# Pieces of equal distance side by side: a new order of the score steps in the light heads of a hybrid decoder block

## The chip, the cores and the metric

One Trainium2 chip, all 8 cores, one program launched once. Cores 2b and 2b + 1 share batch element b. Each of them computes half of the output rows, every second block of 128 positions, and nothing is exchanged between cores. The time is device microseconds of the slowest core, the median of several executions.

## The reference, cut to what matters

```python
BATCH, SEQ, D_MODEL, N_HEADS_A, HEAD_DIM_A = 4, 4096, 1024, 8, 64
h = rms_norm(x, norm_g)
q, k, v, z_a, u, vb, z_b, g_a, g_b = split(h @ w_in)
# branch A: causal differential attention with ALiBi
s = einsum('bqhmd,bkhmd->bhmqk', q, k) * 64 ** -0.5      # two maps m per head
s = s - slopes[h] * dist;  s = where(dist >= 0, s, -1e30) # slopes[h] = 2 ** -(h + 1)
p = softmax(s);  a = p[m=0] - lam * p[m=1];  o = a @ v    # v: 128 wide per head
y_a = rms_norm(o, subln_g) * (1 - lam_init) * silu(z_a)
# branch B: gMLP gating over chunks of 128 positions
y_b = gelu(u) * (tril(w_s) @ layer_norm(gelu(vb)) + b_s) * silu(z_b)
merged = sigmoid(g_a) * (y_a @ w_a) + sigmoid(g_b) * (y_b @ w_b)
out = rms_norm(x + merged @ w_out, final_g)
```

## The kernel before

A core holds 16 own query blocks and all 32 key blocks of its batch element: 16 at the positions of its own queries (`which` = 0) and 16 of the other core's (`which` = 1). A slope makes distant keys vanish, so a head looks back only `WINDOW[h]` blocks of each kind: 2, 3, 5, 9, then 16 for heads 0 to 7. Heads run in the order 7, 6, ..., 0, one pass p each.

The kernel has three parts. First x is normalized and transposed and head 7 is projected. Then come the eight attention passes. Last come the remaining projections, gating and output products. The change touches the attention passes of heads 2, 1 and 0, which are p = 5, 6, 7.

**Steps.** Own query blocks are taken in four groups G of four blocks. `head_steps(h)` lists the steps of a head. A step fills up to 512 score columns for each of the two maps, in four of the eight PSUM banks (two alternate). It consists of pieces `(j, which, c0, c1, i_d, off)`: keys of block j of kind `which` against query columns c0 to c1 of the group, stored at column `off` of the step. Before the change, a piece is one key block against all of the group's query blocks that see it, and pieces of less than four blocks are packed into steps by `fill`.

For each step the engines do this:

- TensorE, `qk`: two matmuls per piece (map m uses rows 64m to 64m + 63 of the array). The scores of step n wait until the exponentials of step n − 2 are done.
- ScalarE, L904: exponentials of both maps in one ACTIVATE per segment. The bias of the segment holds the ALiBi term: it depends on the distance of the blocks, so `segments` cuts a step wherever the bias column changes. The grain `GRAIN[h]` is the stretch of queries that shares one reference distance: 128 columns for heads 0 and 1, 256 for head 2, 512 for the others. For `which` = 1 the block at the diagonal has a third kind of column (`kind` 2), because on one of the two cores it is wholly masked. That column then holds −30000.
- GpSimd, L596: one multiplication with a triangle for each piece that begins on the own diagonal.
- TensorE, `pv`: per query block and map one 128 × 129 matmul into an accumulator region. The eight regions of a group lie in three banks (3, 3 and 2 regions). Blocks without a triangle come first, waiting for the exponentials. Those with one come last, waiting for GpSimd.
- VectorE, `output`: when a bank has its last product in the group (`LAST_IN`), the rest of the seven pieces of `finalize` of the previous group is done and then the bank is copied out (L1017). The next group's products into that bank wait for the copy. The pieces of `finalize` (L1029 to L1047) are otherwise strewn in, two after each pair of steps.

**Projection between.** While pass p runs, TensorE also computes the projections K, Q and V of head p + 1, 20 units of 8 quanta (a quantum is one matmul of 512 columns, or four of 128 for V), and in pass 7 nine units of z_a. All units go through one PSUM bank, so a unit begins only when VectorE has cast the last one (L1007, L1010, L1003). Steps are taken in pairs. `quanta_of(p)` is a planner: a dynamic program over assumed costs that says how many quanta stand before (`mid`) and after (`after`) the products of each pair. Its costs depend on exponentials (`segments`), masks and columns, so it plans anew for a changed list of steps. The program order of TensorE is

```python
            for i, (p, pair, before, mid, after) in enumerate(PAIRS):
                if i + 1 < len(PAIRS):
                    for n in PAIRS[i + 1][1]:
                        qk(n)
                early = 1 if group_ends_inside(pair) else 0
                for n in pair[:early]:
                    pv(n)
                for k in range(before, mid):
                    quantum(p + 1, k)
                for n in pair[early:]:
                    pv(n)
                for k in range(mid, after):
                    quantum(p + 1, k)
```

VectorE's order has the same skeleton with `proj_evict` for finished units and `output` for steps. GpSimd also issues eight weight transfers (L558) in the first steps of pass 7, one after each step's masks.

Of the kernel before, what the change touches and what calls it, by code (L numbers as in the profile page):

```python
# [44 lines left out]
def fill(pieces):  # L45

    bins = []
    for x in sorted(pieces, key=lambda x: x[2] - x[3]):
        for b in bins:
            if sum(y[3] - y[2] for y in b) + x[3] - x[2] <= 512:  # L50
                b.append(x)
                break
        else:
            bins.append([x])
    return bins


def head_steps(h):

    W = WINDOW[h]
    steps = []
    for G in range(4):
        s0 = 4 * G
        narrow = [[], []]
        wide, masked = [], []
        for j in range(max(0, s0 - (W - 1)), s0 + 4):
            lo = max(s0, j)
            hi = min(s0 + 3, j + W - 1)  # L70
            if hi < lo:
                continue
            for which in range(2):
                x = (j, which, (lo - s0) * 128, (hi - s0 + 1) * 128, j - s0 if j >= s0 else -1)
                if hi - lo < 3:
                    narrow[which].append(x)
                elif j == s0:
                    masked.append([x])
                else:
                    wide.append([x])  # L80
        own, oth = fill(narrow[0]), fill(narrow[1])
        both = []
        for b in list(own):
            for c in list(oth):
                if sum(x[3] - x[2] for x in b + c) <= 512:
                    own.remove(b)
                    oth.remove(c)
                    both.append(b + c)
                    break
# [19 lines left out]
def segments(h, step):  # L109
# [5 lines left out]
    for j, which, c0, c1, i_d, off in pieces:  # L115
        cuts = {c0, c1} | set(range(c0 - c0 % g + g, c1, g))
        if which and i_d >= 0:
            cuts |= {min(c0 + 128, c1)}
        cuts = sorted(cuts)
        for a, b in zip(cuts, cuts[1:]):  # L120
            block = 4 * G + -(-b // g) * g // 128 - 1
            kind = 2 if which and i_d >= 0 and a < c0 + 128 else which
            out.append((off + a - c0, off + b - c0, bias_column(h, kind, block - j)))
# [3 lines left out]
def masked_pieces(step):  # L127

    return [x for x in step[1] if not x[1] and x[4] >= 0]
# [1167 lines left out]
```

## Time and profile before

| what | value |
|---|---|
| median of 3 runs | 1219.71 us (1219.59 to 1221.6) |
| the profiled execution | 1220.09 us |
| its span, slowest core (core 4) | 1219.0 us (cores 1211.4 to 1219.0) |
| granted TensorE clock, mean by core | 0.991 to 0.993 |
| TensorE busy | 1142.0 us, 94% |
| ScalarE busy | 678.5 us, 56% |
| VectorE busy | 558.4 us, 46% |
| GpSimd busy | 141.3 us, 12% |
| exponentials, L904 | 696, mean 754 ns |

The share of an engine is the time in which at least one of its instructions runs. The span runs from the first to the last instruction of the core, and what the time has above it lies around the program. In a timeline row, "x8" is a merged run of instructions of one line, the first number its start, the second its length from first start to last end, and a bracket is idle time before it with what ended it. A matmul's own length in the profile holds its way through the array, so the pace of a burst is read from the start of the next group and not from its end. A window row gives its stretch and length, then busy time and count of PE (TensorE matmul), PEld (its weight loads), DVE (VectorE), ACT (ScalarE) and POOL (GpSimd), then the granted clock as a share of full speed, the DMA share and GB/s. A row of the list of waits gives who waited for whom, the total in us, how many times, and the longest. A few per cent of matmul records are missing: a run of "x7" of eight is such a case.

### The profile page before, as it was taken

How to read it: one execution, taken by the hardware profiler on the slowest of the kernel's cores; microseconds unless marked ns; L12 is line 12 of the kernel's file. 1: busy time of each engine (PE TensorE's matmuls, PEld its weight loads, DVE VectorE, ACT ScalarE, POOL GpSimd, SP SyncE). 2: the span in 40 equal slices, each digit the busy share in tenths (PEclk: the TensorE clock that was granted, in tenths of full speed). 3: DMA queues.
4: the chain of work that ended last, by engine and by line, in shares of the span. 5: the costliest groups of instructions: out<-in, count | busy, mean ns of one | idle time of the engine just before them, and what ended most of it. 6: DMA issues, size and time to landing. Idle time of an engine off the chain costs nothing.

```text
span 1219.0 us, 26671 instructions; the slowest of 8 cores (1211.4 to 1219.0 us)
## 1 busy us (share of the span) xinstructions
PE 1142.0 (94%) x9770; PEld 675.9 (55%) x9886; DVE 558.4 (46%) x1016; ACT 678.5 (56%) x1133; POOL 141.3 (12%) x187
## 2 busy tenths in 40 slices
PE   1888999999999999999999889999999999999997
PEld 1554676676576576685757534445554444444443
DVE  3783325335235334335454779513476221233377
ACT  4777887888888887777664723533332111111153
POOL 1012102103102102112121600200000010101000
PEclk9999999999999999999999989999999999999999
DMA  8973000003000004002000912432363050725024
GB/s 244 300 155 53 1 3 2 1 2 53 1 2 2 1 2 53 2 3 35 3 1 2 124 16 35 63 42 36 83 126 53 1 70 1 180 28 70 1 104 173
DMA packets 69389, 64.84 MB, mean 53 GB/s; under 512 B 6032, under 2 KB 58640, under 8 KB 69264
## 3 DMA queue, kind: packets, MB, share of 16 engines
q0 software_dynamic: 52000, 25.43, 16.4%
q1 hardware_dynamic: 17264, 37.70, 9.5%
q8 instruction: 84, 1.38, 0.5%
q14 instruction: 41, 0.34, 0.1%
HBM read 80.16 MB, written 8.39 MB: 73 GB/s over the span
## 4 chain that ended last, share of the span: by engine, by line
PE 85%; DVE 5%; issue 4%; ACT 2%; SPq 2%; DMA 1%; DVEq 0%; ACTq 0%
PE psall L765 30%; PE psall L706 13%; PE psall L664 12%; PE psall L670 9%; PE psall L687 9%; PE psall L782 5%; PE psall L833 5%; ACT sb_P L904 2%; DMA sb_xt<-x 1%; SPq L509 1%; PE psall L643 1%; DVE sb_fin L1044 1%; DVE sb_xs L991 1%; DVE sb_ss_all L1047 1%; PE psall L798 1%
## 5 line engine op out<-in xcount | busy, mean ns | idle before, releaser
L904 ACT ACTIVATE sb_P<-psall,sb_bias 128x256 bf16<-128x256 f32 (+3 forms) x696 | 467.1, 754 | 136.8 <-PE psall L687 136.1
L765 PE MATMUL psall<-sb_hT_own,sb_wh 128*128 128x512 bf16 x1181 | 276.8, 379 | 1.4
L706 PE MATMUL psall<-sb_V,sb_P 128*128 128x129 bf16 x3192 | 219.0, 220 | 4.2 <-DVE sb_fo L1017 3.2
L706 PEld LDWEIGHTS psall<-sb_V,sb_P 128*128 128x128 bf16 x3192 | 194.3, 98 | 42.6 <-issue 14.9
L765 PEld LDWEIGHTS psall<-sb_hT_own,sb_wh 128*128 128x128 bf16 x1208 | 116.3, 98 | 131.4
L936 ACT ACTIVATE sb_tA<-psall 128x512 bf16<-128x512 f32 x96 | 57.3, 597 | 219.4 <-PE psall L765 219.3
L596 POOL TENSOR_TENSOR sb_P<-sb_P,sb_trim 128x256 bf16<-128x256 bf16 x128 | 89.5, 712 | 499.2 <-ACT sb_P L904 499.1
L687 PE MATMUL psall<-sb_QT,sb_KT 64*128 64x512 bf16 (+3 forms) x1060 | 134.5, 328 | 8.3 <-ACT sb_P L904 6.2
L664 PE MATMUL psall<-sb_hT_own,sb_wqkv 128*128 128x512 bf16 x473 | 122.1, 389 | 6.9 <-issue 4.4
L1010 DVE CAST sb_V<-psall 128x512 bf16<-128x512 f32 x56 | 38.7, 692 | 149.1 <-PE psall L670 148.8
L687 PEld LDWEIGHTS psall<-sb_QT,sb_KT 64*128 64x128 bf16 x1060 | 46.1, 93 | 58.7 <-issue 31.2
L1007 DVE CAST sb_KT<-psall 128x512 bf16<-128x512 f32 x56 | 38.7, 691 | 86.4 <-PE psall L664 86.2
L664 PEld LDWEIGHTS psall<-sb_hT_own,sb_wqkv 128*128 128x128 bf16 x512 | 44.5, 100 | 60.7 <-issue 23.3
L670 PE MATMUL psall<-sb_wqkv,sb_hT_own 128*128 128x128 bf16 x1024 | 65.8, 219 | 1.3 <-DVE sb_V L1010 1.1
L670 PE MATMUL psall<-sb_wqkv,sb_hT_oth 128*128 128x128 bf16 x1024 | 64.0, 219 | 1.4 <-DVE sb_V L1010 1.2
L670 PEld LDWEIGHTS psall<-sb_wqkv,sb_hT_own 128*128 128x128 bf16 x1024 | 57.6, 98 | 12.4 <-issue 12.4
L664 PE MATMUL psall<-sb_hT_oth,sb_wqkv 128*128 128x512 bf16 x233 | 60.3, 387 | 3.8 <-issue 2.4
L670 PEld LDWEIGHTS psall<-sb_wqkv,sb_hT_oth 128*128 128x128 bf16 x1024 | 57.5, 98 | 9.9 <-issue 9.6
L1184 DVE TENSOR_TENSOR sb_Z<-sb_tA,psall 128x512 bf16<-128x512 bf16 x32 | 22.0, 687 | 87.7 <-ACT sb_tA L936 87.7
L765 PE MATMUL psall<-sb_YB,sb_wh 128*128 128x512 bf16 x251 | 60.0, 379 | 0.3
L765 PE MATMUL psall<-sb_YA,sb_wh 128*128 128x512 bf16 x249 | 59.8, 379 | 0.4
L782 PE MATMUL psall<-sb_wh,sb_hT_own 128*128 128x512 bf16 x251 | 56.8, 387 | 0.3
(125 smaller groups left out, 992.2 us busy)
## 6 DMA issues: line engine op xcount, KB each, us to landing
sb_xt<-x SPq DMA_DIRECT2D x32, 512.0 KB, 9.2
sb_wh<-w_in POOLq DMA_DIRECT2D x24, 512.0 KB, 10.6
sb_wqkv<-w_in POOLq DMA_DIRECT2D x11, 512.0 KB, 8.2
sb_o_n<-x SPq DMA_DIRECT2D x8, 512.0 KB, 10.7
sb_YA<-x SPq DMA_DIRECT2D x8, 512.0 KB, 9.2
out<-sb_o_n SPq DMA_DIRECT2D x16, 256.0 KB, 2.1
out<-sb_YA SPq DMA_DIRECT2D x16, 256.0 KB, 2.1
sb_wh<-w_a POOLq DMA_DIRECT2D x4, 512.0 KB, 6.4
```

The source lines that it names most:

```text
L596: e.tensor_tensor(out=blk, in0=blk, in1=trim[:, :].unsqueeze(1).to_broadcast([128, 2, 128]), op=ALU.mult).then_inc(s_mask, 1)
L664: mm = e.matmul(bank(b), lhsT=wt[:, q, w0:w0 + 128], rhs=ht[:, q, lo:lo + 512], start=(q == 0), stop=(q == 7))
L670: mm = e.matmul(bank(b)[:, b4 * 128:(b4 + 1) * 128], lhsT=ht[:, dc, lb * 128:(lb + 1) * 128], rhs=wV[wi][:, dc, w0:w0 + 128], start=(dc == ...
L687: mm = e.matmul(S[:, off:off + c1 - c0], lhsT=KT[p % 2][64 * m:64 * m + 64, bi * 128:(bi + 1) * 128], rhs=QT[p % 2][64 * m:64 * m + 64, G ...
L706: mm = e.matmul(reg, lhsT=P[n % NP][:, m, a:a + 128], rhs=V[p % 2][:, NOWN * which + j, 0:VW], start=first, stop=False, skip_group_check=True)
L765: mm = e.matmul(bank(b), lhsT=wt[:, dc, c4 * 128:(c4 + 1) * 128], rhs=srcT[:, dc, tg * 512:(tg + 1) * 512], start=(dc == 0), stop=(dc == 7))
L782: mm = e.matmul(bank(b), lhsT=hT_own[:, dc, s * 128:(s + 1) * 128], rhs=WB[hf][:, dc, :], start=(dc == 0), stop=(dc == 7))
L833: mm = e.matmul(bank(b), lhsT=MT[:, ec, s * 128:(s + 1) * 128], rhs=WB[hf][:, ec, :], start=(ec == 0), stop=(ec == 7))
L904: ex = e.activation(out=P[n % NP][:, :, a:b], in_=S[:, :, a:b], func=AF.Exp, scale=0.125, bias=bias[:, col:col + 1])
L936: e.activation(out=tA[a % 2][:], in_=bank(b), func=func).then_inc(s_empty[b], 1)
L1007: e.tensor_copy(out=dst[p % 2][:, lo:lo + 512], in_=bank(b)).then_inc(s_pev, 1)
L1010: e.tensor_copy(out=V[p % 2][:, vg * 4:(vg + 1) * 4, 0:128], in_=bank(b).rearrange("p (b e) -> p b e", b=4)).then_inc(s_pev, 1)
```

## The change

Heads 3 to 7 (`GRAIN` 512) keep their steps; the old code for them is now `wide_steps`. Heads 0, 1 and 2 get `near_steps`. There a piece is one key block against at most one grain of queries. Pieces are collected in lots of one kind and one distance between the last query block of the grain and the key block, so that all pieces of a lot have the same bias column, and `fill` packs whole lots into steps. `segments` joins neighbouring stretches that have the same column. Steps with triangles come first in a group.

By the two versions of the functions, for p = 5, 6 and 7: the steps stay 35, 23 and 16, and their columns 17920, 11520 and 7936. The exponentials go from 92, 90 and 62 to 48, 24 and 16, the pieces from 56, 44 and 38 to 92, 90 and 62. There are 16 triangles in each pass; in passes 6 and 7 they stood on nearly every second step, in ones and twos, and now stand in fours on the first step of each group. The plan of quanta changes in passes 5 and 6, not in 7. The last step that touches an accumulator bank changes at five places. In pass 5, groups 1 to 3, the third bank is now finished one step before the group's end (step 13 instead of 14, 23 instead of 24, 33 instead of 34). In pass 7, group 0, the first bank is finished in step 3 instead of 1. `output` therefore asks for the latest of the three banks.

```diff
-def fill(pieces):
+def width(pieces):
+    return sum(x[3] - x[2] for x in pieces)
+
+
+def fill(lots):
     bins = []
-    for x in sorted(pieces, key=lambda x: x[2] - x[3]):
+    for lot in sorted(lots, key=lambda lot: -width(lot)):
         for b in bins:
-            if sum(y[3] - y[2] for y in b) + x[3] - x[2] <= 512:
-                b.append(x)
+            if width(b) + width(lot) <= 512:
+                b.extend(lot)
                 break
         else:
-            bins.append([x])
+            bins.append(list(lot))
     return bins

+PLAIN, TRIANGLE, PARITY, GONE = range(4)
...
+def near_steps(h, G):
+    W, s0, g = WINDOW[h], 4 * G, GRAIN[h] // 128
+    lots = {}
+    for first in range(s0, s0 + 4, g):
+        for j in range(max(0, first - (W - 1)), first + g):
+            for which in range(2):
+                lo, hi = max(first, j), min(first + g - 1, j + W - 1)
+                dj = first + g - 1 - j
+                if lo == j and which:
+                    lots.setdefault((1, dj, GONE), []).append(
+                        (j, which, (lo - s0) * 128, (lo - s0 + 1) * 128, GONE))
+                    lo += 1
+                if lo <= hi:
+                    lots.setdefault((which, dj, PLAIN), []).append(
+                        (j, which, (lo - s0) * 128, (hi - s0 + 1) * 128, TRIANGLE if lo == j else PLAIN))
+    return sorted(fill([lots[k] for k in sorted(lots)]), key=lambda b: -sum(x[4] == TRIANGLE for x in b))

 def head_steps(h):
...
-        for b in wide + masked + sorted(own + oth + both, key=lambda b: min(x[2] for x in b)):
+        for b in wide_steps(h, G) if GRAIN[h] == 512 else near_steps(h, G):

 def segments(h, step):
...
-            out.append((off + a - c0, off + b - c0, bias_column(h, kind, block - j)))
+            col = bias_column(h, kind, block - j)
+            if out and out[-1][2] == col:
+                out[-1] = (out[-1][0], off + b - c0, col)
+            else:
+                out.append((off + a - c0, off + b - c0, col))

-                if LAST_IN[g, 2] == n:
+                if max(LAST_IN[g, ob] for ob in range(3)) == n:
                     piece[0], piece[1] = 0, g
```

## Rows read from the trace of the kernel before

**Rows 1.** Page of the profile, part 1: busy time, share and instructions.
```profile
PE 1142.0 (94%) x9770; PEld 675.9 (55%) x9886; DVE 558.4 (46%) x1016; ACT 678.5 (56%) x1133; POOL 141.3 (12%) x187
```

**Rows 2.** Windows, the three stretches of heads 2, 1 and 0.
```profile
545.40:610.00 64.60, 62.38 (x746) 44.03 (x752) 32.64 (x59) 45.72 (x92) 12.32 (x18) 1.00 0.13 18
610.00:670.50 60.50, 54.89 (x623) 37.25 (x627) 32.03 (x59) 33.99 (x90) 11.89 (x16) 1.00 0.01 2
670.50:712.00 41.50, 32.13 (x301) 19.39 (x304) 30.48 (x56) 23.36 (x62) 19.21 (x24) 0.96 0.84 102
```

**Rows 3.** List of TensorE's waits, 555 to 715 us.
```profile
PE psall L706 <- DVE sb_fo L1017: 3.2, 8, 0.9
...
PE psall L687 <- ACT sb_P L904: 1.2, 3, 0.5
...
PE psall L643 <- ACT sb_P L904: 1.1, 1, 1.1
...
PE psall L664 <- ACT sb_P L904: 0.5, 1, 0.5
```

**Rows 4.** Timeline, exponentials of 1024 and of 256 elements.
```profile
308.22 2.12 ACT L904 ACTIVATE sb_P<-psall,sb_bias 128x1024 bf16<-128x1024 f32 x2 [0.56 <-PE psall L687]
...
617.19 3.02 ACT L904 ACTIVATE sb_P<-psall,sb_bias 128x256 bf16<-128x256 f32 x8 [1.52 <-PE psall L687]
```

**Rows 5.** Timeline, bursts of scores and what starts next.
```profile
571.91 0.60 PE L687 MATMUL psall<-sb_QT,sb_KT 64*128 64x512 bf16 x4
...
572.44 0.63 PE L706 MATMUL psall<-sb_V,sb_P 128*128 128x129 bf16 x8
...
677.92 0.61 PE L687 MATMUL psall<-sb_QT,sb_KT 64*128 64x256 bf16 x10
...
678.47 1.90 PE L643 MATMUL psall<-sb_hT_own,sb_wqkv 128*128 128x512 bf16 x8
```

**Rows 6.** Timeline, projection units of V in head 2's pass.
```profile
592.67 1.95 PE L670 MATMUL psall<-sb_wqkv,sb_hT_own 128*128 128x128 bf16 x32 [0.30 <-DVE sb_V L1010]
...
605.14 1.95 PE L670 MATMUL psall<-sb_wqkv,sb_hT_oth 128*128 128x128 bf16 x32 [0.62 <-DVE sb_V L1010]
...
606.92 1.07 PE L706 MATMUL psall<-sb_V,sb_P 128*128 128x129 bf16 x16
```

**Rows 7.** Timeline, entries of heads 1 and 0, and after a group's end.
```profile
613.02 0.69 DVE L1010 CAST sb_V<-psall 128x512 bf16<-128x512 f32 x1 [0.17 <-PE psall L670]
...
613.63 0.34 PE L687 MATMUL psall<-sb_QT,sb_KT 64*128 64x384 bf16 x2 [0.49 <-ACT sb_P L904]
...
656.54 1.95 PE L670 MATMUL psall<-sb_wqkv,sb_hT_own 128*128 128x128 bf16 x32 [0.37 <-DVE sb_V L1010]
...
675.41 1.67 PE L643 MATMUL psall<-sb_hT_own,sb_wqkv 128*128 128x512 bf16 x7 [1.37 <-DVE sb_V L1010]
```

**Rows 8.** Timeline of head 0's pass: VectorE, TensorE and GpSimd.
```profile
682.11 0.68 DVE L1003 COPY sb_wqkv<-psall 128x512 f32<-128x512 f32 x1
...
683.15 1.67 PE L643 MATMUL psall<-sb_hT_own,sb_wqkv 128*128 128x512 bf16 x7 [1.11 <-ACT sb_P L904]
...
691.82 1.36 DVE L1017 COPY sb_fo<-psall 128x387 f32<-128x387 f32 x3 [0.17 <-DVE sb_ss_all L1047]
...
692.53 0.22 PE L706 MATMUL psall<-sb_V,sb_P 128*128 128x129 bf16 x1 [0.91 <-DVE sb_fo L1017]
...
696.30 1.30 POOL L596 TENSOR_TENSOR sb_P<-sb_P,sb_trim 128x256 bf16<-128x256 bf16 x2 [4.92 <-ACT sb_P L904]
...
697.76 1.99 POOL L596 TENSOR_TENSOR sb_P<-sb_P,sb_trim 128x256 bf16<-128x256 bf16 x2 [0.16 <-ACT sb_P L904]
...
700.18 1.36 DVE L1017 COPY sb_fo<-psall 128x387 f32<-128x387 f32 x3 [0.17 <-DVE sb_ss_all L1047]
```

**Rows 9.** Timeline and window of core 4 at the end of attention.
```profile
703.20 3.46 PE L643 MATMUL psall<-sb_hT_own,sb_wqkv 128*128 128x512 bf16 x8 [0.82 <-DVE sb_wst L1003]
...
704.00:707.00 3.00, 3.00 (x14) 1.35 (x13) 0.25 (x1) 0.00 (x0) 0.00 (x0) 0.54 0.03 4
```

More of the change, by code:

```diff
@@ L55, in fill, with wide_steps @@
     return bins
+PLAIN, TRIANGLE, PARITY, GONE = range(4)
+WIDE_DIAGONAL = GONE
+def wide_steps(h, G):
+    W, s0 = WINDOW[h], 4 * G
+    narrow = [[], []]
+    wide, diagonal = [], []
+    for j in range(max(0, s0 - (W - 1)), s0 + 4):
+        lo, hi = max(s0, j), min(s0 + 3, j + W - 1)
+        if hi < lo:
+            continue
+        for which in range(2):
+            d = PLAIN if j < s0 else WIDE_DIAGONAL if which else TRIANGLE
+            x = (j, which, (lo - s0) * 128, (hi - s0 + 1) * 128, d)
+            if hi - lo < 3:
+                narrow[which].append([x])
+            elif j == s0:
+                diagonal.append([x])
+            else:
+                wide.append([x])
+    own, oth = fill(narrow[0]), fill(narrow[1])
+    both = []
+    for b in list(own):
+        for c in list(oth):
+            if width(b + c) <= 512:
+                own.remove(b)
+                oth.remove(c)
+                both.append(b + c)
+                break
+    return wide + diagonal + sorted(own + oth + both, key=lambda b: min(x[2] for x in b))
@@ L114, in segments @@
     out = []
-    for j, which, c0, c1, i_d, off in pieces:
+    for j, which, c0, c1, d, off in pieces:
         cuts = {c0, c1} | set(range(c0 - c0 % g + g, c1, g))
-        if which and i_d >= 0:
+        if d == GONE:
             cuts |= {min(c0 + 128, c1)}
@@ L121, in segments @@
             block = 4 * G + -(-b // g) * g // 128 - 1
-            kind = 2 if which and i_d >= 0 and a < c0 + 128 else which
-            out.append((off + a - c0, off + b - c0, bias_column(h, kind, block - j)))
+            kind = 2 if d == GONE and a < c0 + 128 else which
+            col = bias_column(h, kind, block - j)
+            if out and out[-1][2] == col:
+                out[-1] = (out[-1][0], off + b - c0, col)
+            else:
+                out.append((off + a - c0, off + b - c0, col))
     return out
 def masked_pieces(step):
-    return [x for x in step[1] if not x[1] and x[4] >= 0]
+    return [x for x in step[1] if x[4] in (TRIANGLE, PARITY)]
 def open_blocks(step):
-    return [(x, k) for x in step[1] for k in range((x[3] - x[2]) // 128) if k or x[1] or x[4] < 0]
+    return [(x, k) for x in step[1] for k in range((x[3] - x[2]) // 128) if k or x[4] not in (TRIANGLE, PARITY)]
 def pairs_of(p):
@@ L718, in pv @@
                 for piece, k in WORK[n]:
-                    masked = k == 0 and not piece[1] and piece[4] >= 0
+                    masked = k == 0 and piece[4] in (TRIANGLE, PARITY)
                     if masked != waited:
```

27 lines of the change are left out of this document (1 added, 26 removed).

## The prediction

> **What bounds the kernel now.** I read the page's shares first, then the slices, the three stretches that the change touches, TensorE's waits in them, and last the order of time around each wait. The reader should see that TensorE is busy 94% of the span and ScalarE 56% [rows 1]. The change edits only the step lists of heads 2, 1 and 0. For the five heads before them, old and new functions give the same steps in the same order and the same plan of projection matmuls, so everything up to the first exponential of head 2 stays. What follows is three stretches, cut where the exponentials of each head begin, as the counts 92, 90 and 62 confirm [rows 2]. ScalarE is idle there for 64.6 − 45.7 = 18.9, 60.5 − 34.0 = 26.5 and 41.5 − 23.4 = 18.1 us. TensorE is idle for 2.2, 5.6 and 9.4 us, 17 in all. By the list of waits most of the 17 us ends on VectorE: accumulator copies, projection evictions. ScalarE ends 1.2 + 1.1 + 0.5 = 2.8 us at most [rows 3]. So 156 fewer exponentials free an engine that nearly nobody waits for.
>
> **ScalarE's saving.** Two exponentials of 1024 elements take 2.12 us, 1.06 each; eight of 256 take 3.02, or 0.378 each [rows 4]. The slope is (1.06 − 0.378)/768 = 0.89 ns per element, the fixed part 0.378 − 256 × 0.00089 = 0.15 us. Elements don't change, so 156 × 0.15 = 23 us leave ScalarE. A pair of full steps falls from 3.02 us to 2 × 1.06 = 2.12. The page "ScalarE: Activation LUTs" of the Trainium skill (section "Rules for kernel authors") budgets about 0.3 us per ACTIVATE; by it 47 us would leave the engine, which changes nothing as long as TensorE waits for others.
>
> **TensorE's added work.** A score piece is two matmuls, one per half of the rows. From the new lists: heads 2, 1, 0 go from 56, 44, 38 pieces to 92, 90, 62, so 106 pieces or 212 matmuls more, over the same columns. What do more pieces over equal columns cost? Two steps of scores (1024 columns) take, from their first matmul to the next group's start, 0.53 us as 4 matmuls and 0.55 as 10 [rows 5]. That is 0.02 us for three more pieces, 7 ns a piece, or less by the rounding of two places. The two halves run side by side, and a piece costs little but its columns. 106 × 7 ns = 0.7 us at most by these rows; I take 4 ns, 0.4 us. No row has more than 10 matmuls; after the change heads 1 and 0 have 16. Bounds: nothing, and, if each added piece cost a full 128-column matmul as in the projections (32 in 606.92 − 605.14 = 1.78 us, so 56 ns [rows 6]), 106 × 56 = 5.9 us. Against the change speaks "TensorE: Matmul & The Clock Gate" of the Trainium skill, section "Back-to-back issue gap": weight load plus matmul of 128 columns sustains about 81 ns. By it 212 added matmuls would be an estimated 17 us. The projections' 56 ns, weight load included, contradict it here.
>
> **Where TensorE's waits go**, stretch by stretch. Masks, value products, copies and pieces of finalize keep their number.
>
> Head 2. quanta_of lays the 160 projection matmuls otherwise. Before, pairs 15 and 16 both carry 8 matmuls before and 8 after their products, so the next unit waits for the cast of the last: 0.62 us at 605.14 [rows 6]. After, pairs 14 to 17 have 8 after the products only, and products lie between: −0.6 us. The third accumulator bank of groups 1 to 3 is now done one step before the group ends (step 13 of 5 to 14, and so on), so its copy leaves the queue of three that holds the cast back 0.30 us at 592.67 [rows 6]: −0.3 us. Together −0.9.
>
> Into head 1. The fourth score step waits 0.49 us for ScalarE [rows 7]. The pair's exponentials end 3.02 − 2.12 = 0.9 us sooner, so that wait goes. The next projection unit also needs the cast that stands behind the three copies. It ends at 613.71 [rows 7], about 0.2 us before that unit goes, so alone this would hide the gain; but one copy (0.4 us) has left, which lets 0.4 through: −0.4. In the first group, copy and finalize order stay as they are, and by my walk 0.1 is lost. Later one unit moves from after pair 8's products to the last pair. This takes away two stalls of some 0.4 us, the unit right after a group's end and the one after the next scores (the first of them is in [rows 7]), and adds one of 0.6 (a V cast awaited across the scores, as in [rows 6]) and one of 0.6 (across a single step's products), but at the entry of head 0 more TensorE work then lies over VectorE's copies and the 1.37 us wait there [rows 7] shrinks by some 0.9. Together −0.4 + 0.1 − 0.8 + 1.2 − 0.9 = −0.9.
>
> Head 0. VectorE is the loop here: copies start at 691.82 and 700.18, 8.36 us apart, TensorE waits 0.9 us for the first of them at a group's start [rows 8], and some 0.25 for the second, and faster exponentials don't shorten that. Besides the two 0.49 us waits at the entries, ScalarE's share of rows 3 is here a rest of 0.27 us and the 1.11 us booked on it at 683.15 [rows 8]; the latter is really the cast at 682.11 behind a copy, as bank 0 of group 0 was done in step 1. After, that copy too comes at step 3. The eviction is early, TensorE gains 0.9, and then the first products of group 1 wait for three finalize pieces and three copies in one row: evict 680.5, pieces from 681.1, 2.5 us, copies from 683.6, products at 684.4 and again 684.9 instead of 684.66. Gained and given back; with later groups in VectorE's own rhythm I take +0.4.
>
> Masks. Four now fall on the first step of a group (heads 1, 0), none on others. A pair of masks takes 1.30 us, or 1.99 when VectorE is busy beside it [rows 8], so four take 2.6 to 4.0. One full exponential ends 0.55 + 1.06 = 1.6 us after the scores begin, the masks by 4.2 to 5.6. Between a pair's scores and its products lie these scores, a unit, the products of the pair before, the next scores and another unit: 0.55 + 1.8 + 0.9 + 0.65 + 1.8 = 5.7 us (16 products at 57 ns as one unit's 32 matmuls at 56): covered. If late in the one tight place, step 5 of head 1, which is second of its pair and has two exponentials ahead, up to 1 us. I take 0. GpSimd's eight weight transfers, queued between masks in head 0's first steps, now stand behind fewer masks, and their data isn't used before 713.
>
> Sum: 0.4 − 0.9 − 0.9 + 0.4 = −1.0 us. The profiled execution has a time of 1220.09 on a span of 1219.0; 1220.09 − 1.0 = 1219.1, and it lies 0.38 above the median shown, so 1218.7.
>
> **Rivals.** What a measurement of this kernel can tell from no change is about 0.2%, 2.4 us: faster begins below 1217.3, slower above 1222.1.
>
> *A, faster: the clock.* After waits of 0.9 us and 0.82 us TensorE runs eight 512-column matmuls in 3.46 us; the same eight take 1.90 at 678.47 [rows 5]. The granted clock of 704 to 707 is 0.54, so most of it was at the 1.2 GHz level [rows 9]. If other waits before it leave the clock at 2.4 GHz, 3.46 − 1.90 = 1.5 us more come back: 1217.2 and, with a few tenths of ScalarE's waits in head 0, 1216.8. Against: the same waits of VectorE stand ahead of it after the change, so the same stretch is likely. The reverse, one more stretch, costs 1.5: 1220.2.
>
> *B, faster: VectorE's chain loosens.* ScalarE's 2.8 us come back whole and the bank-2 copy helps in each group of head 2: 1219.7 − 2.8 − 0.9 + 0.4 = 1216.4 (ScalarE, head 2, pieces; head 1's −0.4 is in the 2.8).
>
> *C, slower: narrow pairs starve.* If weight loads or issue can't keep 16 matmuls of 128 columns at the pace of 10, up to 5.9 us come instead of 0.4: 1224.3. It decides for slower once the added pieces cost 0.4 + 1.0 + 2.4 = 3.8 us, 36 ns each; at less it is swallowed. For it: no row has four short pairs in succession. Against: the ten matmuls of head 0, with two short pairs at the end, take no more than four long ones.
>
> *D, masks late.* 1 us in head 1, 0.3 in each of four groups of head 0: 2.2, so 1220.9; no change still.
>
> **Numbers.** Forecast with its like 0.54; A 0.14, B 0.13, C 0.10, D 0.09 (half of it with more beside it and so slower). Faster 0.27; slower C 0.10 + 0.05 = 0.15; same 0.58. Range: from A and B (1216.4) up to just above D and the edge of C, 1222.0. The likeliest alone: 1217.5 to 1220.2.
>
> **What would show it.** Right: ScalarE's busy time falls by some 23 us with the span within 2 us of before; score bursts of 16 matmuls take 0.55 to 0.6 us to the next group; no TensorE wait on ScalarE at the entries of heads 1 and 0; the wait for L1017 still 0.9 us per group in head 0; head 2's wait near its end gone. Wrong: bursts near 1 us (C), products waiting for L596 (D), the last half-speed stretch gone (A), copies less than 8.3 us apart in head 0 (B).

## The result: slower by 0.24%

| what | before | after |
|---|---|---|
| median, all executions beside each other | 1220.65 us (18) | 1222.63 us (18) |
| ratio after to before, undisturbed executions | | 1.0024, 95% interval 1.0014 to 1.0033 |
| profiled execution, time / span of the slowest core | 1220.09 / 1219.0 us | 1221.52 / 1220.5 us |
| exponentials | 696 | 540 |

The highest times (1396.91 before, 1378.69 after) are of executions in which a die ran at a lower clock; the ratio leaves those out. It is 2.9 us of 1220, with 1.7 to 4.0 inside the interval. The forecast was 1218.7 and no change, with a range that ended at 1222.0.

The page of the changed kernel, part 1, and its costliest group on ScalarE:

```profile
PE 1153.0 (94%) x10098; PEld 680.0 (56%) x10098; DVE 561.3 (46%) x1016; ACT 655.1 (54%) x977; POOL 140.0 (11%) x187
...
L942 ACT ACTIVATE sb_P<-psall,sb_bias 128x1024 bf16<-128x1024 f32 (+3 forms) x540 | 443.8, 890 | 161.4 <-PE psall L725 160.7
```

Against [rows 1], ScalarE has lost 156 instructions and 678.5 − 655.1 = 23.4 us, and the span has not followed.

Windows of the kernel after, core 0, cut exactly at the first exponential of heads 2, 1 and 0 and at the first matmul after attention:

```profile
546.24:613.04 66.80, 64.06 (x833) 46.33 (x832) 34.82 (x61) 39.08 (x49) 13.06 (x18) 1.00 0.13 18
613.04:670.42 57.38, 53.57 (x682) 36.95 (x680) 31.76 (x57) 24.14 (x25) 11.09 (x16) 1.00 0.01 2
670.42:714.49 44.07, 33.57 (x379) 21.15 (x378) 32.38 (x60) 16.49 (x16) 18.64 (x24) 1.00 0.82 97
```

[Rows 2] are cut at round numbers of core 4 and can't be set against these to a tenth. So all stretches below are cut at the same events, from each kernel's own trace:

| stretch, us, core 0 | before | after | difference |
|---|---|---|---|
| head 2, first exponential to head 1's first | 65.06 | 66.80 | +1.74 |
| head 1, to head 0's first | 60.08 | 57.38 | −2.70 |
| head 0, to the first matmul after attention | 40.85 | 44.09 | +3.24 |
| sum ("the stretch") | 165.99 | 168.26 | +2.27 |

These sums repeat within 0.1 us on all cores, but for two things. Odd cores lose less in head 2 (66.33). And on four of eight cores in both kernels a half-speed stretch of TensorE adds 1.0 to 1.6 us in head 0. The mean of eight cores goes from 166.71 to 168.72, +2.0 us. The rest of the program doesn't move: from the stretch's end to the program's end it is 505.9 to 506.5 us in both, and the passes of heads 7 to 3 take 448.1 to 449.3 us, by core, in both. The start up to the first exponential takes 90 to 98 us, by core, in both kernels.

The first exponential of each head is an exact mark, but it doesn't stand at the same place among TensorE's work in both kernels, as the plan of projection matmuls differs. The better account follows the pairs of steps. Pairs are counted from 0. The time at which a pair's exponentials begin, from head 2's first:

```
core 0                              before    after    lost so far
head 2, pair 1                        3.34     3.35       0.0
head 2, pair 2                        6.62     8.36      +1.74
head 2, pair 4                       13.93    16.53      +2.60
head 2, pair 12                      40.30    42.92      +2.62
head 1, pair 0                       65.06    66.80      +1.74
head 1's last unit done, first z_a matmul  129.80  130.93  +1.13
first matmul after attention        165.99   168.26      +2.27
```

So in head 2 the change loses 1.74 us before pair 2 and 0.86 more up to pair 4, around the first group's end. It gains 0.87 in the rest of head 2 and 0.6 in head 1, and loses 1.14 from z_a's first matmul to the end of attention (37.33 us instead of 36.19). Timeline of the kernel after, core 0, at the first loss:

```profile
546.23 2.27 ACT L942 ACTIVATE sb_P<-psall,sb_bias 128x1024 bf16<-128x1024 f32 x3 [0.77 <-PE psall L725]
...
548.73 1.83 POOL L624 DMA_DIRECT2D sb_wqkv<-w_in  x2 [3.14 <-PE psall L708]
...
550.55 3.02 POOL L634 TENSOR_TENSOR sb_P<-sb_P,sb_trim 128x256 bf16<-128x256 bf16 x4
...
551.31 0.39 PE L744 MATMUL psall<-sb_V,sb_P 128*128 128x129 bf16 x4
...
552.02 0.61 PE L744 MATMUL psall<-sb_V,sb_P 128*128 128x129 bf16 x8 [0.32 <-POOL sb_P L634]
552.19 0.86 DVE L1074 TENSOR_TENSOR sb_fin<-sb_fo,sb_rl 128x512 f32<-128x512 f32 x1
552.97 1.15 DVE L1077 TENSOR_TENSOR sb_fin<-sb_fo,sb_rl 128x512 f32<-128x512 f32 x1
553.72 0.39 PE L744 MATMUL psall<-sb_V,sb_P 128*128 128x129 bf16 x4 [1.08 <-POOL sb_P L634]
```

The first pair's two exponentials are over by some 548.4. In GpSimd's queue two issues of z_a's weights stand ahead of the masks. They wait until TensorE has finished the last V unit of head 2 (the 3.14 us with L708), start at 548.73 and take 1.83 us, so the masks begin at 550.55, 4.32 us after the first exponential. Steps 0 and 1 carry two triangles each, and products that begin at 551.31 wait 0.32 + 1.08 us for them. The same issues stood in the same place before, and masks began after 4.32 us too. Below is the same place in the kernel before, core 0, whose first exponential is at 543.35:

```profile
545.85 1.83 POOL L586 DMA_DIRECT2D sb_wqkv<-w_in  x2 [3.14 <-PE psall L670]
...
547.67 1.94 POOL L596 TENSOR_TENSOR sb_P<-sb_P,sb_trim 128x256 bf16<-128x256 bf16 x3
...
548.42 1.07 PE L706 MATMUL psall<-sb_V,sb_P 128*128 128x129 bf16 x16
```

There the first pair held one triangle and not four. A mask takes some 0.65 us, so the first of the three was over by 548.4, when the pair's 16 products began, and they passed without a pause. The other two masks were for the next pair.

### The profile page after: what moved, and what is told of

It is laid out like the page before. It is cut to its first block, busy times and chain, and to the rows that moved or that the text cites. A ratio compares the mean times of both kernels' runs of the same rounds, so it can differ in the third digit from the quotient of the medians.

```text
span 1220.5 us, 27031 instructions; the slowest of 8 cores (1214.8 to 1220.5 us)
## 1 busy us (share of the span) xinstructions
PE 1153.0 (94%) x10098; PEld 680.0 (56%) x10098; DVE 561.3 (46%) x1016; ACT 655.1 (54%) x977; POOL 140.0 (11%) x187
## 4 chain that ended last, share of the span: by engine, by line
PE 86%; DVE 5%; issue 3%; SPq 2%; ACT 2%; DMA 1%; POOL 0%; DVEq 0%; ACTq 0%; POOLq 0%
PE psall L803 30%; PE psall L744 13%; PE psall L702 13%; PE psall L708 9%; PE psall L725 9%; PE psall L820 5%; PE psall L871 5%; SPq L547 1%; ACT sb_P L942 1%; DMA sb_xt<-x 1%; PE psall L681 1%; DVE sb_fin L1082 1%; DVE sb_ss_all L1085 1%; PE psall L836 1%; PE psall L846 1%
## 5 line engine op out<-in xcount | busy, mean ns | idle before, releaser
L942 ACT ACTIVATE sb_P<-psall,sb_bias 128x1024 bf16<-128x1024 f32 (+3 forms) x540 | 443.8, 890 | 161.4 <-PE psall L725 160.7
L702 PE MATMUL psall<-sb_hT_own,sb_wqkv 128*128 128x512 bf16 x512 | 130.6, 391 | 2.2 <-DVE sb_KT L1045 1.1
L725 PEld LDWEIGHTS psall<-sb_QT,sb_KT 64*128 64x128 bf16 x1272 | 50.6, 93 | 55.8 <-issue 29.6
L708 PE MATMUL psall<-sb_wqkv,sb_hT_own 128*128 128x128 bf16 x1024 | 65.8, 219 | 0.6 <-issue 0.2
L708 PE MATMUL psall<-sb_wqkv,sb_hT_oth 128*128 128x128 bf16 x1024 | 64.0, 219 | 1.5 <-DVE sb_V L1048 1.5
L702 PE MATMUL psall<-sb_hT_oth,sb_wqkv 128*128 128x512 bf16 x256 | 64.3, 387 | 0.5 <-DVE sb_KT L1045 0.4
L708 PEld LDWEIGHTS psall<-sb_wqkv,sb_hT_own 128*128 128x128 bf16 x1024 | 57.6, 98 | 11.5 <-issue 11.4
L708 PEld LDWEIGHTS psall<-sb_wqkv,sb_hT_oth 128*128 128x128 bf16 x1024 | 57.6, 98 | 9.1 <-issue 8.8
```

Of the source, the lines that this page charges most:

```text
L702: mm = e.matmul(bank(b), lhsT=wt[:, q, w0:w0 + 128], rhs=ht[:, q, lo:lo + 512], start=(q == 0), stop=(q == 7))
L708: mm = e.matmul(bank(b)[:, b4 * 128:(b4 + 1) * 128], lhsT=ht[:, dc, lb * 128:(lb + 1) * 128], rhs=wV[wi][:, dc, w0:w0 + 128], start=(dc == ...
L725: mm = e.matmul(S[:, off:off + c1 - c0], lhsT=KT[p % 2][64 * m:64 * m + 64, bi * 128:(bi + 1) * 128], rhs=QT[p % 2][64 * m:64 * m + 64, G ...
L942: ex = e.activation(out=P[n % NP][:, :, a:b], in_=S[:, :, a:b], func=AF.Exp, scale=0.125, bias=bias[:, col:col + 1])
```

## The experiments

In all that follow, "stretch" is the sum of the table, and numbers are of cores without the half-speed stretch where nothing else is said. The first two edits and the two with tiny masks were run together; the kernel before took 1219.96 us beside them.

**Weights issued after the second step's masks.**

```diff
-                if n == FIRST[p] and p == 5:
+                if n == FIRST[p] + 2 and p == 5:
```

> After the change, but GpSimd's two issues of the z_a weights (1.83 us, in front of the four masks of head 2's first pair) moved behind that pair's masks. Theory GpSimd (the loss at head 2's start, 1.73 us on even cores and 1.27 on odd ones, is four masks queued behind these issues): masks start 1.8 us earlier, the products of the first pair wait at most 0.1 us, pair 2's exponentials come 6.6 to 6.7 us after head 2's first instead of 8.36, and the stretch from head 2's first exponential to the first matmul after attention falls from 168.3 to about 166.6 us on undisturbed even cores. Rival, ScalarE or score bursts: nothing moves, pair 2 stays at 8.4.

Head 2 fell to 65.08 us, the z_a matmuls began at 129.20 instead of 130.93, and no product waited for a mask there. Here are GpSimd and the products of core 0:

```profile
547.46 2.54 POOL L634 TENSOR_TENSOR sb_P<-sb_P,sb_trim 128x256 bf16<-128x256 bf16 x4 [1.90 <-ACT sb_P L942]
...
549.94 1.83 POOL L624 DMA_DIRECT2D sb_wqkv<-w_in  x2
...
551.28 1.07 PE L744 MATMUL psall<-sb_V,sb_P 128*128 128x129 bf16 x16
...
559.21 0.22 PE L744 MATMUL psall<-sb_V,sb_P 128*128 128x129 bf16 x1 [0.74 <-DVE sb_fo L1055]
```

So 1.72 us of head 2's loss is the queue's order. The masks begin at 547.46, 1.26 us after the first exponential and not 4.32: 1.83 us of the difference are the two issues, and some 1.2 us are their wait for TensorE, which the masks had to sit out behind them. The expectation counted the issues alone. The wait of 0.74 us at the first group's end stays: that one isn't the queue. In this profile all eight cores had a half-speed stretch in head 0 (44.98 us and more), so the stretch came out at 167.44 to 168.1, and the single time was 1222.07. Nothing follows from that time.

**Head 2's triangle steps in two pairs.**

```diff
-    return sorted(fill([lots[k] for k in sorted(lots)]), key=lambda b: -sum(x[4] == TRIANGLE for x in b))
+    steps = sorted(fill([lots[k] for k in sorted(lots)]), key=lambda b: -sum(x[4] == TRIANGLE for x in b))
+    if g == 2:
+        steps[1], steps[2] = steps[2], steps[1]
+    return steps
```

> After the change, but in head 2 the second step with triangles changes places with the step behind it, so that a pair carries two triangles and not four at the start. Theory GpSimd: two masks end 1.3 us after the weight issues, near the time of the products, so pair 2 comes at 6.6 to 7.1 us; masks then stand beside other pieces of finalize, so the wait at the first group's end (0.74 + 0.25 us) may stay. Stretch 166.6 to 167.3 us. Rival: nothing moves.

Head 2 65.56 us, z_a at 129.68, stretch 166.99. The single time was 1225.34, but its slowest core, core 6, reached its first exponential only at 101.8 us, where the others took 91 to 98: that lies ahead of the edit. With only two masks behind the issues 1.24 of the 1.74 us are gone. Late masks and many masks are one cause, and either remedy takes most of it.

**Both together.**

> After the change, with both edits: the z_a weight issues behind the first pair's masks, and head 2's triangles in different pairs. weights_later brought head 2's pass to 65.08 us from 66.80, triangles_apart to 65.56. Theory (one queue, GpSimd's): the two remove the same wait, so together no more than weights_later, 65.1 us; what is left over the 64.47 us of tiny masks is VectorE's slowing beside masks, 0.6 us. Rival, two independent losses: 63.8 us.

Head 2 65.08, z_a 129.21, head 1 57.38, head 0 44.08, stretch 166.53 us. That is 1.73 less than after, no better than the later issue alone, and still 0.54 over before. The time was 1220.47 (before beside it 1217.92).

**Masks that cost next to nothing, in either kernel.** The edit is the same in both. It multiplies 2 of a triangle's 128 columns, in all eight heads, so these kernels leave the causal triangle out and give another output:

```diff
-                    blk = P[n % NP][:, :, off:off + 128]
-                    e.tensor_tensor(out=blk, in0=blk, in1=trim[:, :].unsqueeze(1).to_broadcast([128, 2, 128]),
+                    blk = P[n % NP][:, :, off:off + 2]
+                    e.tensor_tensor(out=blk, in0=blk, in1=trim[:, 0:2].unsqueeze(1).to_broadcast([128, 2, 2]),
```

> After the change, each mask cut from 128 columns to 2 per map in all eight heads (the triangle is left out of the output). Theory masks: both of the losses that are laid to masks go, the products' wait at head 2's start (1.7 us) and the slowing of VectorE's finalize pieces (0.86 to 1.15 us in place of 0.69) ahead of the copies of heads 2 and 0. The stretch falls from 168.3 to 164.5 to 165.5 us, below before's 166.0, as the gains of the new plan stay. Copies in head 0 come about 8.0 us apart in place of 8.5. Rival, copies late because bank 0 is done late or because finalize is in one row: only the 1.7 go, stretch 166.5.

> The kernel before with the same cut of the masks. It tells what masks cost there. Theory: VectorE's pieces lose 0.3 us of slowing per group in heads 1 and 0, no wait for masks stood there; stretch 166.0 to about 165.0 us, copies in head 0 8.0 instead of 8.36 us apart. If masks cost nothing before, 166.0 stays.

| us | head 2 | head 1 | head 0 | stretch |
|---|---|---|---|---|
| after, tiny masks | 64.47 | 57.37 | 42.40 | 164.24 |
| before, tiny masks | 65.08 | 59.77 | 39.98 | 164.83 |

This is the experiment that decides. Without masks the change is a gain, 0.6 us. With them it is a loss of 2.27. Masks cost the old order 165.99 − 164.83 = 1.16 us and the new order 168.26 − 164.24 = 4.02 us, so 2.9 us of the difference are masks. The two single times, 1220.76 and 1220.8, don't show this, as the start moves them: the first exponential comes at 101.3 and 100.8 us on one core of each.

Cut at z_a's first matmul in place of head 0's first exponential, the same traces (core 0) give the change's worth by part:

| us, after minus before | head 2 | head 1, to z_a | from z_a to the end | sum |
|---|---|---|---|---|
| full masks | +1.74 | −0.61 | +1.14 | +2.27 |
| tiny masks | −0.61 | −0.33 | +0.33 | −0.61 |

Inside head 2, pair 4 begins at 14.20 us with tiny masks after the change, 14.81 with the weights later, and 13.93 before. So of the 0.86 us lost around the first group's end 0.6 come with the masks, and 0.25 stay without them. The copies show where in head 0. Before, the starts of groups of copies were 9.22, 10.19, 8.37 and 8.41 us apart on core 0, counted from the last group of head 1. After, they are 11.84, 8.51, 8.56, 8.43. With tiny masks in the kernel after, the copies of VectorE start so:

```profile
682.89 1.36 DVE L1055 COPY sb_fo<-psall 128x387 f32<-128x387 f32 x3 [0.17 <-DVE sb_ss_all L1085]
...
690.95 1.36 DVE L1055 COPY sb_fo<-psall 128x387 f32<-128x387 f32 x3 [0.17 <-DVE sb_ss_all L1085]
...
699.00 1.36 DVE L1055 COPY sb_fo<-psall 128x387 f32<-128x387 f32 x3 [0.17 <-DVE sb_ss_all L1085]
```

They are 8.06 and 8.05 us apart, and 8.05 in the kernel before with tiny masks, though the finalize pieces, copies and casts of a group are the same work. So full masks lengthen VectorE's work in such a group by 8.37 − 8.05 = 0.32 us in the old order and by 0.46 to 0.51 in the new. The last interval, 8.41 to 8.43, is the same with tiny masks. Timelines of the kernel after, core 0, show the pieces beside four masks in head 0:

```profile
681.71 3.00 POOL L634 TENSOR_TENSOR sb_P<-sb_P,sb_trim 128x256 bf16<-128x256 bf16 x4 [1.88 <-ACT sb_P L942]
...
683.06 1.11 DVE L1080 TENSOR_TENSOR sb_o_n<-sb_fin 128x512 bf16<-128x512 f32 x1
...
684.27 0.97 DVE L1082 TENSOR_TENSOR sb_fin<-sb_o_n 128x512 f32<-128x512 bf16 x1
...
685.35 0.69 DVE L1085 TENSOR_REDUCE sb_ss_all<-sb_fin 128x4 f32<-128x512 f32 x1
...
686.21 1.36 DVE L1055 COPY sb_fo<-psall 128x387 f32<-128x387 f32 x3 [0.17 <-DVE sb_ss_all L1085]
```

A piece that takes 0.69 us alone takes 1.11 and 0.97 here, all of it ahead of the copies, and in the list of waits of core 0 (545 to 715 us) the longest wait for L1055 is 1.5 us, against 0.9 in [rows 3]:

```profile
PE psall L744 <- DVE sb_fo L1055: 5.0, 7, 1.5
...
PE psall L744 <- POOL sb_P L634: 1.4, 2, 1.1
```

**Head 2 with its old steps**, heads 1 and 0 with the new ones. The new `segments` still joins equal neighbours, so head 2 has 86 exponentials here and not 92.

```diff
-        for b in wide_steps(h, G) if GRAIN[h] == 512 else near_steps(h, G):
+        for b in wide_steps(h, G) if GRAIN[h] >= 256 else near_steps(h, G):
```

> The change without head 2: heads 1 and 0 with the new steps, head 2 with the old. Theory: head 2's pass is as before, 65.06 us, as its +1.7 on even cores is its own masks; into head 0 the stretch stays 0.5 us shorter than before in head 1 (about 129.3 at head 0's z_a start against 129.80 before, 130.93 after), and head 0 keeps its loss of 1.1 (37.3). Stretch on undisturbed cores 166.6. Rival, one common cause in all three heads (short score pairs, ScalarE): head 2 still loses part and the stretch is above 167.

Head 2 65.08, head 1 57.43, head 0 44.20, stretch 166.71 us, 1.55 less than after. Changing only heads 1 and 0 is about as good as repairing head 2 (166.53), and still 0.7 over the kernel before, 165.99. The single time was 1218.45, with 1217.92 beside it.

**Bank 0 of head 0's first group copied late, in the kernel before.** This takes over one property of the new order, that all three banks of group 0 are copied at step 3, and nothing else.

```diff
+        LAST_IN[28, 0] = LAST_IN[28, 2]
```

> The kernel before, with one part of the change alone: in head 0's first group the copy of the first bank is held back to the group's last step, as the change has it. Theory (of the 1.1 us that head 0 loses, a part is that the copy and the remaining pieces of finalize no longer stand under the first pair's work): from z_a start to the end of attention 36.19 becomes 36.5, the 0.33 us by which the kernels with tiny masks differ, while the 0.27 and 0.96 us waits before group 1 go and a wait of about 1 us at its first products comes. Rival: it gives nothing back and 36.19 falls by 0.9 to 35.3; then the whole of the loss is the masks'.

Heads 2 and 1 stayed at 65.08 and 60.07. Head 0 took 43.6 to 44.0 us, and all cores had a half-speed stretch. On cores 3 and 5 it lies in the last interval of the copies, 9.67 and 9.84 us instead of 8.41; without these 1.3 and 1.4 us head 0 took 42.6, 1.7 over before. That is worse than expected and more than the whole loss of 1.14 us. The single time was 1219.39, with 1219.29 beside it. The timeline, core 0:

```profile
679.74 2.12 DVE L1045 TENSOR_TENSOR sb_fin<-sb_o_n 128x512 f32<-128x512 bf16 x1
680.00 1.31 POOL L597 TENSOR_TENSOR sb_P<-sb_P,sb_trim 128x256 bf16<-128x256 bf16 x2
...
682.83 1.36 DVE L1018 COPY sb_fo<-psall 128x387 f32<-128x387 f32 x3 [0.17 <-DVE sb_ss_all L1048]
...
683.53 0.22 PE L707 MATMUL psall<-sb_V,sb_P 128*128 128x129 bf16 x1 [2.05 <-DVE sb_fo L1018]
```

One piece took 2.12 us instead of 0.69 beside two masks, on all eight cores (2.11 to 2.12), and the products behind it waited 2.05 us. The late copy puts the remaining pieces ahead of all three copies, so what a mask adds to a piece lands on the path. The kernel after has no piece of that length, so the size doesn't carry over; that a late copy exposes the pieces does.

**Two triangles in each of two steps, in heads 1 and 0** (on top of the two edits of head 2).

```diff
+    if g == 1:
+        k = 2 if h == 0 and G else 1
+        one, two = steps[0], steps[k]
+        steps[0], steps[k] = one[:2] + two[2:], two[:2] + one[2:]
```

> later_and_apart, and in heads 1 and 0 each four triangles split over two steps (the two steps exchange their second halves, 8 exponentials more). In head 0 the two steps stand in different pairs. Theory masks: the finalize pieces are slowed for 1.3 us at a time and not 3.0, as before the change; the copies of head 0 come 8.3 instead of 8.5 us apart, 37.33 becomes 36.7 to 37.0. Rival, only the number of masks counts and they are 16 in either case: 37.3 stays.

Head 0 took 42.53 to 42.70 us instead of 44.08, a larger gain than expected, with copies of the middle groups 8.12 to 8.29 us apart. But head 1 gave back 0.67 (57.38 to 58.05), where both steps of each pair of halves have two exponentials again, 32 in head 1 in place of 24, 24 in head 0 in place of 16. Stretch 165.66 at its shortest, 0.33 less than before. The first single time was 1218.74, with 1219.29 beside it. Timed in five rounds:

> The same kernel as masks_two_and_two, timed: the change with its GpSimd work put where it doesn't hurt. Its stretch is 165.7 us undisturbed against 166.0 before and 168.3 or 167.8 after the change. Theory: the loss of 0.24% is gone and no gain is seen, ratio 0.999 to 1.001. Rival, a part of the loss lies outside the stretch (start, projections behind, clock): 1.001 to 1.003.

The ratio was 0.9988, interval 0.9976 to 1.0. The loss is gone, and what is left can't be told from no change.

**Is VectorE the limit at all? z_a's casts on ScalarE**, which has room: it is idle for 44.07 − 16.49 = 27.6 us in head 0 after, and for 18.1 before. Units of z_a are then cast out of PSUM by ScalarE behind the next pair's exponentials. The core of the edit, in the kernel with both repairs of head 2 and in the kernel before:

```diff
+ON_SCALAR = (8,)
...
+            def scalar_casts(i):
+                p, pair, before, mid, after = PAIRS[i]
+                if p + 1 not in ON_SCALAR:
+                    return
+                for u in range(before // 8, after // 8):
+                    e.wait_ge(s_proj, NPROJ * (p + 1) + u + 1)
...
+                    e.activation(out=out, in_=src, func=AF.Copy).then_inc(s_pev, 1)
...
+                if n == PAIRS[pair_at][1][-1]:
+                    if pair_at:
+                        scalar_casts(pair_at - 1)
+                    pair_at += 1
```

> later_and_apart with the nine z_a evictions of head 0's pass moved from VectorE to ScalarE, each behind the exponentials of the next pair. Theory: VectorE's row of copies and finalize pieces is the loop of head 0 and ScalarE has room there only since the change (2.12 us of 3.3 to 4.2 per pair). The loop falls from 8.5 us by two evictions of 0.6 to about 7.3, TensorE's own 7.0 is near; from z_a start to the end of attention 37.3 becomes 32 to 33.5 us. Rival, TensorE waits longer for ScalarE's later eviction: 36 or more.

> The same move of the nine evictions in the kernel before, where ScalarE has 3.02 us of exponentials per pair. Theory: exponentials plus eviction take 3.02 + 0.6 us and stand in the way of the evictions, the unit behind a pair's scores waits for them: the stretch of head 0, 36.2 us before, becomes 34 to 36. If it falls as far as in the kernel after, the freed time of ScalarE isn't needed for it.

| us | stretch | z_a to the end | head 0 | time beside 1217.92 |
|---|---|---|---|---|
| after, repaired, z_a's casts moved | 157.08 | 27.89 | 34.64 | 1208.94 |
| before, z_a's casts moved | 159.60 | 29.80 | 34.45 | 1213.12 |

Both fell by far more than expected: z_a's part from 37.33 to 27.89 and from 36.19 to 29.80 us. VectorE was the loop of head 0. The gain is in TensorE's waits, here on core 0 after the change and with the casts moved:

```profile
PE psall L813 <- DVE sb_zmore L1041: 3.1, 1, 3.1
...
PE psall L817 <- ACT sb_zmore L956: 0.9, 1, 0.9
```

The last cast of z_a stood behind three copies, and the first matmul after attention waited 3.1 us for it; now 0.9. TensorE's waits for the copies fell from 5.0 to 1.4 us, by the lists of 545 to 715 us. And here the change is worth something: with VectorE relieved, the new order beats the old by 2.5 us on the shortest cores and 2.2 in the mean of eight (157.4 against 159.6), 1.9 of it in z_a's part. With VectorE in charge it was 0.5 slower. The new order has the two repairs of head 2 in this comparison; they take away its own loss there, and head 2 is 65.08 us in both. No core of either kernel has a half-speed stretch in head 0, which adds to what the times show.

**The same for heads 1 and 0** (`ON_SCALAR = (7, 8)`).

> z_casts_scalar_after with the twenty evictions of head 1's pass on ScalarE too. Theory: at each group's end in head 1 the eviction no longer stands behind three copies and the copies no longer behind evictions: the 1.06, 0.5, 0.2 us waits there go and the path from head 2's first exponential to z_a's start falls from 129.2 to 126.5 to 128. Rival: ScalarE takes up an eviction only behind 2.12 us of exponentials and the waits of units for it grow: 129 or more.

> The same kernel as casts_scalar_heads_1_0 (152.9 us from head 2's first exponential to the end of attention on an undisturbed core, against 166.0 before), timed. Theory: the 13 us are all on the path: ratio 0.9885 to 0.9915, as single cores still meet the half-speed stretch. Rival: part of it comes back later in waits for weights, 0.993 or more.

> The kernel before with the same 29 evictions on ScalarE. Theory: the freed ScalarE time of the change is what makes room, so here the stretch ends clearly later than 152.9 us: head 0 29.6 against 27.7 as seen, head 1 with 3.02 us of exponentials per pair takes back 1 to 3 us; 156 to 158 us, ratio 0.992 to 0.994. If it comes to 153 too, the change is worth nothing even then.

On the new order: head 1 53.7, head 0 34.09, stretch 152.82 us at its shortest. Seven cores lie between 152.8 and 154.2, and core 2, with a half-speed stretch behind a wait of 2.52 us, took 157.23. The single time was 1208.84. On the old order: head 1 62.4, head 0 33.6, stretch 161.0 to 161.4, worse than with z_a alone. A likely reason, not tested, is that in head 1 many short exponentials stand ahead of each cast. In five rounds beside the kernel before (1222.15):

| kernel | median, us | ratio to before, 95% interval |
|---|---|---|
| new order, casts of heads 1 and 0 on ScalarE | 1208.61 | 0.9896, 0.9878 to 0.9915 |
| old order, the same casts | 1215.3 | 0.9951, 0.9932 to 0.9969 |
| new order, triangles two and two | 1219.14 | 0.9988, 0.9976 to 1.0 |

The first is 1.0% faster than the kernel before and so better than both kernels of this case. About half of that, 0.5%, the casts give on the old order alone; the new order with head 2 repaired is worth the rest. Its timeline in head 0, core 0, shows how the roles change:

```profile
677.89 2.12 ACT L965 ACTIVATE sb_P<-psall,sb_bias 128x1024 bf16<-128x1024 f32 x2 [0.70 <-PE psall L729]
679.90 0.60 ACT L956 ACTIVATE sb_wqkv<-psall 128x512 f32<-128x512 f32 x1
...
680.82 1.36 DVE L1085 COPY sb_fo<-psall 128x387 f32<-128x387 f32 x3 [0.82 <-PE psall L748]
...
687.42 1.36 DVE L1085 COPY sb_fo<-psall 128x387 f32<-128x387 f32 x3 [0.81 <-PE psall L748]
```

A cast takes ScalarE 0.60 us and stands right behind the two exponentials. The copies are 6.60 us apart instead of 8.5, and VectorE now waits 0.8 us for TensorE where TensorE used to wait for VectorE. With eight exponentials of 0.378 us [rows 4] in place of two, each cast would come 0.9 us later. That count says that the old order should get less out of the same edit, and z_a's part took 29.80 us with it against 27.89. No run changed the exponentials alone, so the count stays an argument.

## Why the prediction failed

The forecast of no change missed by a term that it put at nothing, the masks. They also make most of what the term of head 0 was short of.

**ScalarE: right.** 23.4 us left it where 23 were worked out (0.15 us for each of 156), and none of it reached the span. By the 0.3 us per ACTIVATE of the page "ScalarE: Activation LUTs" of the Trainium skill (section "Rules for kernel authors") it would have been an estimated 47 us; the measurement decides.

**TensorE's added matmuls: right.** A burst of 16 short score matmuls begins at 612.47 and the next group at 613.02 in the timeline after, core 0:

```profile
612.47 0.62 PE L725 MATMUL psall<-sb_QT,sb_KT 64*128 64x128 bf16 x16
...
613.02 0.63 PE L744 MATMUL psall<-sb_V,sb_P 128*128 128x129 bf16 x8
```

0.55 us for 16, as for ten in [rows 5] and 0.02 more than for four long ones. So a piece costs nothing that these rows resolve, rival C is false.

**Head 2 behind its first group: right.** −0.87 us where −0.9 was predicted for the new plan and the third bank's copy. Which of the two gave how much was not separated.

**Head 1: sign right, size off.** −0.6 us for −0.9. The wait for ScalarE at its entry is gone, as predicted. With tiny masks in both kernels the gain is only 0.33 us, so about half of it came from masks standing elsewhere, which no term of the sum had.

**"I take 0" for the masks: this is the step that failed.** The runs give +2.9 us in its place, the difference between the two orders of what tiny masks take away. Its reasoning looked at heads 1 and 0, where the cover of 5.7 us did hold: no product there waits for a mask. It missed head 2 twice over. The new list puts four triangles in the first pair of the head where there was one. And two weight issues of 0.92 us each stand ahead of them in GpSimd's queue, with a wait for TensorE's last V unit ahead of the issues; the sentence on queued transfers considered only those of head 0. Cost: 1.74 us, of which 1.40 are direct waits. The second omission is that masks have a price for VectorE even when no one waits for them. Around the first group's end of head 2 it is 0.6 of the 0.86 us lost. The pieces took 0.86, 1.15, 1.02 and 0.97 us there instead of 0.69, and the copies came late:

```profile
560.25 1.36 DVE L1055 COPY sb_fo<-psall 128x387 f32<-128x387 f32 x3 [0.17 <-DVE sb_ss_all L1085]
...
560.96 0.22 PE L744 MATMUL psall<-sb_V,sb_P 128*128 128x129 bf16 x1 [0.74 <-DVE sb_fo L1055]
```

The old order had such overlaps too (1.99 for two masks in [rows 8]). The prediction read that row as what masks cost GpSimd and didn't ask what they cost the pieces beside them.

**Head 0: +0.4 was mis-sized, it measured +1.14.** The swap was foreseen: the eviction comes earlier, then pieces and copies in one row, products predicted at 684.4 to 684.9 on core 4. What came is a wait of 1.50 us at 686.92 on core 0. Two lengthened pieces are (1.11 + 0.97) − 2 × 0.69 = 0.70 us of it. With tiny masks in both kernels this part is 0.33 us longer after the change, close to the +0.4 of the sum; the other 0.81 us come with the masks.

The sum that the runs give: −0.87 − 0.6 + 1.14 + 1.74 + 0.86 = +2.27, where −1.0 was predicted, which holds +0.4 for added pieces. With tiny masks the same parts sum to −0.6, so apart from the masks the sum was off by 0.4. Rival D named late masks, but put them in heads 1 and 0, where no product waits for one, and had no price for VectorE's pieces. Rival A is false for the gain: the half-speed stretch is on four cores of eight in both kernels. Rival B is false: copies in head 0 are never under 8.4 us apart.

What stays open. The 0.25 us of head 2's first group that stay without masks, and the 0.3 us by which head 1 gained less than predicted, have no cause here. How much of head 0's 0.33 us without masks the late copy makes was not separated either: the run meant for it had the piece of 2.12 us, which the kernel after doesn't have.

## What to carry to other kernels

Before gathering work of a side engine into fewer, larger lumps, list all that its queue holds ahead of each lump, its DMA issues first, at the start of every head and not only where the trace shows a wait now. An idle engine isn't a free one: GpSimd's masks lengthened VectorE's pieces here without anyone waiting for GpSimd. A saving on an engine that nobody waits for is worth nothing until work of the limiting engine is moved to it. Here 156 fewer exponentials made the kernel 0.24% slower. Moving VectorE's casts onto ScalarE made the old order 0.5% faster, and the new one, with head 2 repaired, 1.0%.

## What the runs showed of the hardware

**GpSimd and VectorE take turns.** The odd cores lost 1.27 us at head 2's start, the even ones 1.74, on the same program. The timeline of core 1, after:

```profile
547.05 2.55 POOL L634 TENSOR_TENSOR sb_P<-sb_P,sb_trim 128x256 bf16<-128x256 bf16 x4
...
547.47 0.94 DVE L1071 TENSOR_SCALAR sb_rl<-sb_rl,sb_neglam 128x4 f32<-128x4 f32 x1
...
549.75 0.39 PE L744 MATMUL psall<-sb_V,sb_P 128*128 128x129 bf16 x4 [0.62 <-POOL sb_P L634]
```

Undisturbed, four masks take 2.54 us and L1071 0.23 (both in the run with the weights later). On core 0 the masks took 3.02 us, L1071 0.32 and the pieces at 552.19 and 552.97 0.86 and 1.15. Here the masks took 2.55 and L1071 0.94: the masks were hardly held up, and L1071 by some 0.7 us, about one mask. Who is held up changes with who comes first. The page "SBUF — State Buffer" of the Trainium skill, section "SBUF: two separate sides", states such a rule: the port pair that the two share is an exclusive lock for a whole instruction, and the loser blocks. It holds for an instruction of VectorE in a 2-port mode, or for one with two inputs in SBUF beside a GpSimd instruction that reads SBUF. The pieces with two such inputs agree. Their lengthenings of 0.17 to 0.46 us, below one mask's 0.64, agree with waiting for the rest of a mask. The piece of 2.12 us agrees in size, 0.69 + 1.31 = 2.0, but it was recorded as starting 0.26 us before the first of its two masks, which that rule alone doesn't explain.

**TensorE's clock.** In the runs with the issue moved later and with bank 0 copied late, all eight cores showed a stretch at the 1.2 GHz level in head 0, 0.9 to 1.6 us each, where four of eight do in the kernels before and after. With bank 0 copied late it followed the wait of 2.05 us on six cores, and a wait of 0.88 us later in head 0 on cores 3 and 5. With both repairs of head 2, where the steps of head 0 are those of the run with the issue alone moved, it was four of eight. So these runs don't show that a late copy brings it. In the two kernels with z_a's casts alone on ScalarE no core had one.
